# Expert part of a two-block transformer kernel: dot product first and row sum last in each VectorE step, the split ahead of the pair's weight on ScalarE, six buffers for gathered rows

### What does this kernel compute?

```
expert = e1 * N_KEYS + e2                                   # [token, head, 16]
gate = softmax(best)
act  = gelu(einsum('thkd,td->thk', u_tab[expert], xc))      # one dot product of 1024 per pair
out  = einsum('thk,thkd->td', gate * act, v_tab[expert])    # one weighted row per pair
```

### Which lines change?

The dot product of step i moves to the head of VectorE's step and the row sum of the same pair (no longer of the step before) to its end. On ScalarE the pair's weight moves from the end of the step to right behind the split of unit i+3. Two `UV` buffers are added, at places that hold other tiles until the gates and the early activations are made, so gathers 3 and 4 are issued together, and the wait for the saved activations moves from the first load of them to before gather 5. The test that orders chunk loads and gathers loses its `+ 1`. 90 pairs instead of 88 lie in the first stretch (then 38 of the last 72 steps have one instead of 40). Three semaphores (`keys_in`, `bias_tables`, `lam_in`) become one, `tables_in`, which the four loads on ScalarE's queue raise by 16 each, in program order; the two new buffers have a semaphore each.

```diff
-DOT_FUSED = 88
+DOT_FUSED = 90
...
-UV_RING = 4
+UV_RING = 6
...
-        UV = [at(kb, f"UV{j}", [P, 2 * D]) for j, kb in enumerate((112, 48, S + 50, S + 58))]
+        UV = [at(kb, f"UV{j}", [P, 2 * D]) for j, kb in enumerate((112, 48, S + 50, S + 58, S + 70, 104))]
...
@@ GpSimd: chunk_in, and the loop that issues the gathers
                 if q >= LATE:
-                    if q == LATE:
-                        for x in range(2):
-                            pool.wait_ge(act_saved[x], 32 * EARLY)
                     pool.dma_start(act_in[q % 2][:], act_dram[q - LATE]).then_inc(act_back[q % 2], 16)
...
             chunk_in(1)
-            gather(3)
+            for n in range(3, 5):
+                gather(n)
+            for x in range(2):
+                pool.wait_ge(act_saved[x], 32 * EARLY)
+            gather(5)
             q = 2
-            for n in range(4, NS):
-                while q < CHUNK_ROUNDS and weigh_step(RING * (q - 1) - 1) <= DOT_STEP[n - UV_RING] + 1:
+            for n in range(UV_RING, NS):
+                while q < CHUNK_ROUNDS and weigh_step(RING * (q - 1) - 1) <= DOT_STEP[n - UV_RING]:
                     chunk_in(q)
                     q += 1
                 gather(n)
...
@@ ScalarE: the loop over the steps
             for i in range(STEPS):
                 hi_ahead(act, R_F + i // RING, i % RING)
+                if i in DOT_AT:
+                    pair_weight(DOT_AT[i])
                 if i and ORDER[i - 1][0] == "up":
                     act_up(ORDER[i - 1][1])
                 for n in WEIGH_AT.get(i, ()):
                     act_w(n)
-                if i in DOT_AT:
-                    pair_weight(DOT_AT[i])
...
@@ VectorE: the loop over the steps
             for i in range(STEPS):
+                if i in DOT_AT:
+                    dot(DOT_AT[i])
                 lo_ahead(dve, R_F + i // RING, i % RING)
...
-                if i - 1 in DOT_AT:
-                    gathered(DOT_AT[i - 1])
                 if i in DOT_AT:
-                    dot(DOT_AT[i])
+                    gathered(DOT_AT[i])
...
@@ TensorE and VectorE: waits on the tables
-                    pe.wait_ge(keys_in, 16)
+                    pe.wait_ge(tables_in, 16)
-            pe.wait_ge(bias_tables, 32)
+            pe.wait_ge(tables_in, 48)
-            dve.wait_ge(lam_in, 16)
+            dve.wait_ge(tables_in, 64)
```

More of the change, by code:

```diff
@@ L369, in build @@
         bias_mm, bias_out = sem("bias_mm"), sem("bias_out")
-        lam_in, lam_exp = sem("lam_in"), sem("lam_exp")
-        keys_in, bias_tables, relb_made = (
-            sem("keys_in"), sem("bias_tables"), sem("relb_made"))
+        lam_exp = sem("lam_exp")
+        tables_in, relb_made = sem("tables_in"), sem("relb_made")
         out_done = sem("out_done")
@@ L1258, in _ @@
             swish(6)
-            act.dma_start(SK[:], sub_keys).then_inc(keys_in, 16)
+            act.dma_start(SK[:], sub_keys).then_inc(tables_in, 16)
             act.dma_start(crow1[:], bass.AP(c_rows.tensor, D, [[0, P], [1, D]])).then_inc(crow_in, 16)
@@ L1401, in _ @@
                        lambda k: MOD2[:, k:k + 1], hi=rhk)
-            act.dma_start(hotz[:], bias_hot).then_inc(bias_tables, 16)
-            act.dma_start(relb[0:BUCKETS, :], rel_bias).then_inc(bias_tables, 16)
+            act.dma_start(hotz[:], bias_hot).then_inc(tables_in, 16)
+            act.dma_start(relb[0:BUCKETS, :], rel_bias).then_inc(tables_in, 16)
             for n in range(8):
@@ L1437, in _ @@
             act_post(act, tl, 0, 1, 7, 5)
-            act.dma_start(lb_sb[:], bass.AP(b_lambda.tensor, 0, [[0, P], [1, 256]])).then_inc(lam_in, 16)
+            act.dma_start(lb_sb[:], bass.AP(b_lambda.tensor, 0, [[0, P], [1, 256]])).then_inc(tables_in, 16)
             act.wait_ge(lam_exp, 1)
```

### Where does the old version spend its time?

One profiled execution on the slowest core, in us unless ns is written; L12 is line 12 of the kernel. 1 busy time (PEld: TensorE's weight loads), 2 busy tenths in 40 slices (PEclk: granted clock), 3 DMA queues, 4 the chain that ended last, 5 costly groups with the idle time before them and its releaser, 6 DMA issues.

```text
span 3490.7 us, 44837 instructions
## 1 busy us (share of the span) xinstructions
PE 3191.2 (91%) x15685; PEld 2585.4 (74%) x15685; DVE 2470.1 (71%) x4554; ACT 1428.9 (41%) x2461; POOL 264.4 (8%) x237
## 2 busy tenths in 40 slices
PE   7998989899889998898889998788999989889998
PEld 4775557698889987777767776556888866578886
DVE  5998985789979767777777776775756666564344
ACT  5336654343334433333333334464423246533232
POOL 0000000000000122222222210000000000000000
PEclk9999999999999999999999999899999989999999
DMA  5242224533457788888888874721466522113222
GB/s 232 99 136 67 91 76 154 199 110 118 148 159 219 224 306 299 299 306 305 312 321 329 336 281 154 143 68 67 137 195 192 186 70 85 49 63 106 97 97 78
DMA packets 150569, 603.33 MB, mean 173 GB/s; under 512 B 16077, under 2 KB 25421, under 8 KB 133103
## 3 DMA queue, kind: packets, MB, share of 16 engines
q1 hardware_dynamic: 98208, 363.13, 30.2%
q0 software_dynamic: 34528, 207.11, 17.2%
q10 hardware_dynamic: 17646, 30.64, 3.4%
HBM read 549.95 MB, written 50.86 MB: 172 GB/s over the span
## 4 chain that ended last, share of the span: by engine, by line
PE 45%; DVE 31%; ACT 9%; issue 8%; DVEq 3%; DMA 2%; ACTq 0%; PEld 0%; PEldq 0%; SPq 0%; POOL 0%; POOLq 0%
PE ps L425 12%; PE ps L427 12%; PE ps L426 12%; ACT w_hi L403 6%; DVE w_lo L408 4%; DVE UV L2122 4%; DVE Y L2131 3%; DMA mod_in<-w_modr 2%; DVE WL L2113 2%; DVE wf L2106 2%; DVE mod_in L1450 2%; DVE nmax L1956 1%; DVE f_sb L1891 1%; PE ps L2748 1%; DVE A L2082 1%
## 5 line engine op out<-in xcount | busy, mean ns | idle before, releaser
L408 DVE TENSOR_TENSOR w_lo<-raw,w_hi 128x1024 fp32r<-128x1024 f32 x535 | 655.3, 1225 | 475.8 <-ACT w_hi L403 470.4
L425 PE MATMUL ps<-RH,w_hi 128*128 128x512 f32 (+1 forms) x2464 | 926.3, 376 | 62.6 <-DVE RL L530 39.3
L426 PE MATMUL ps<-RL,w_hi 128*128 128x512 f32 (+1 forms) x2464 | 911.6, 370 | 0.0
L427 PE MATMUL ps<-RH,w_lo 128*128 128x512 f32 (+1 forms) x2464 | 911.4, 370 | 0.0
L403 ACT ACTIVATE w_hi<-raw 128x1024 fp32r<-128x1024 f32 x535 | 562.6, 1052 | 411.4 <-PE ps L427 342.2
L425 PEld LDWEIGHTS ps<-RH,w_hi 128*128 128x128 f32 x2464 | 468.2, 190 | 145.3 <-issue 68.9
L426 PEld LDWEIGHTS ps<-RL,w_hi 128*128 128x128 f32 x2464 | 467.9, 190 | 59.7 <-issue 2.2
L427 PEld LDWEIGHTS ps<-RH,w_lo 128*128 128x128 f32 x2464 | 467.4, 190 | 58.7
L2711 PE MATMUL ps<-w_hi,WH 128*128 128x512 f32 x768 | 316.3, 412 | 77.6 <-DVE WL L2113 74.9
L2712 PE MATMUL ps<-w_lo,WH 128*128 128x512 f32 x768 | 306.4, 399 | 0.0
L2713 PE MATMUL ps<-w_hi,WL 128*128 128x512 f32 x768 | 306.0, 398 | 0.0
(11 more groups left out here) (389 smaller groups left out, 4209.5 us busy)
## 6 DMA issues: line engine op xcount, KB each, us to landing
raw<-w_all SPq DMA_DIRECT2D x536, 512.0 KB
mod_in<-w_modr SPq DMA_DIRECT2D x128, 512.0 KB, 4.3
peer_gate_scratch<-Gs POOLq DMA_DIRECT2D x12, 2048.0 KB, 12.1
GL<-peer_gate_scratch POOLq DMA_DIRECT2D x32, 768.0 KB, 6.2
act_scratch<-act_out ACTq DMA_DIRECT2D x72, 192.0 KB, 2.3
act_in<-act_scratch POOLq DMA_DIRECT2D x18, 768.0 KB, 8.1
mod_up<-w_mods SPq DMA_DIRECT2D x4, 2048.0 KB, 18.8
Tb<-bias_row_scratch POOLq DMA_DIRECT2D x32, 256.0 KB, 3.1
```

What stands on the lines that cost most here:

```text
L408: nc.vector.tensor_tensor(w_lo[j][:], raw[j][:], w_hi[j][:].bitcast(F32), ALU.subtract).then_inc(lo_done, 1)
L425: nc.tensor.matmul(out_ap, w_hi[slot][:, k, :], rh, start=start and x == 0, stop=False)
L426: nc.tensor.matmul(out_ap, w_hi[slot][:, k, :], rl, start=False, stop=False)
L427: last = nc.tensor.matmul(out_ap, w_lo[slot][:, k, :], rh, start=False, stop=stop and x == n - 1)
```

### What were the times without the change?

| | |
|---|---|
| median of three runs | 3491.92 us |
| profiled execution | 3492.39 us, span 3490.7 us |
| TensorE busy | 3191.2 us, 91% |
| VectorE busy | 2470.1 us, 71% |
| ScalarE busy | 1428.9 us, 41% |
| GpSimd busy | 264.4 us, 8% |
| mean granted TensorE clock | 0.968 |
| chain that ended last | PE 45%, DVE 31%, ACT 9%, issue 8% |
| DMA | 603.33 MB, mean 173 GB/s |

### What was predicted before the run?

It took the VectorE-ScalarE ring to bound the expert part: 876.49 us now, 759.0 for TensorE alone, a 117.5 us bound less 9 for waits, gain 108.5. Forecast 3384 us; own range 3372 to 3400, 8 in 10 3370 to 3424.

### What happened to the run time?

Faster: a run takes 3.3% less time than it did.

The changed kernel takes 3374.7 us (median of four runs, 3369.17 to 3377.19) against 3490.74 for the kernel before beside it: ratio 0.9667, 95% interval 0.9651 to 0.9684. The forecast was 3384. The profiled execution took 3372.93 us with a span of 3371.3.

The account below looks back on a forecast made before the run.

Parts of the forecast that it names:

- The ring: Expert part: VectorE and ScalarE wait on each other in a loop; a dot-product step takes 5.58 us, 4.03 VectorE's own.
- Point (1): ScalarE: split of unit i+3 ahead of the pair's weight removes VectorE's 1.55 us wait before `w_lo`.
- Point (2): VectorE's new order: weight made beside `w_lo` and `wf`/`WL`; VectorE's 4.05 us step falls under TensorE's mean 4.155.
- the 9 us left for waits: Expert part: allowance for remaining waits at the unit 110 hand-over and in the second stretch, taken off the 117.5 us bound.
- The margin of 0.6 us: Second stretch: `WL` still ready in time by 0.6 us when two steps with pairs meet.
- Points (3) to (5): 90 instead of 88 first-stretch pairs, six buffers with earlier gathers, three semaphores merged into one: nothing each.
- DMA: Expert part: DMA can follow at 352 and 354 GB/s; rival that it becomes the bound, 10%, 3429 us.
- the plateau of the earlier trace rows: Highest DMA rate shown with gathers, weights and chunks together, 421 GB/s at share 1.03; taken as what DMA can give.
- the 354 and the 0.95: Second stretch: 354 GB/s expected after the change; sign to look for, DMA share 0.95 or more at about 352 GB/s.
- The reading 302/0.83 = 364: First stretch: pessimistic DMA rate at a full share, 364 GB/s, said to just suffice; left for the range.
- The slower rival: Expert part: late gathers, held up by busy VectorE at GpSimd's issue, delay `w_lo`, `WL` and TensorE; 3537 us, 3%.
- The clock: TensorE's low clock, about 16 us of the first stretch, goes with the gaps; if it stayed at 0.97, 14 us more.

Follow-up runs that it names:

- experiment 1: Kernel before with only ScalarE's order changed, the pair's weight right behind the split; four buffers, 88 pairs: 3541.75 us, ratio 1.0152.
- experiment 2: Kernel before with only VectorE's order changed, dot product at the head, row sum at the end; four buffers, 88 pairs: 3390.06 us, ratio 0.9715.
- experiment 3: Kernel before with both new orders, but four `UV` buffers and 88 pairs: 3373.44 us, ratio 0.9676.
- experiment 5: Changed kernel with 88 instead of 90 pairs in the first stretch: 3375.48 us, ratio 0.9669 to the kernel before.
- experiment 6: Changed kernel with the old order on both engines and 88 pairs, six buffers kept: 3491.65 us, ratio 0.9998 to the kernel before.
- experiment 8: Changed kernel with one of three products left out in the expert part's units, losing precision: 3294.99 us, ratio 0.9440 to the kernel before.
- experiment 7: Kernel before with both new orders, but two `UV` buffers and 88 pairs: 3481.84 us, ratio 0.9971.

### Why was the prediction right?

**The ring.** Right. Experiments 1 and 2 part it: what decides is the dot product's place on VectorE. With it at the end, the weight and the split stood in line behind it in both of the orders tried on ScalarE (experiment 1 made it worse); at the head, both run beside other work. Read as a loop, though, VectorE's order is what it was: `w_lo`, `wf`, row sum, dot product, in the earlier trace rows and in the timeline after alike. What moved is which step's pair the last two belong to. The dot product of pair i now comes before `w_lo` of unit i+3 instead of behind it, so a whole VectorE step lies between it and the `w_lo` that waits for the split behind the pair's weight. Putting the weight of pair i behind the split of the next step on ScalarE, with VectorE as before, should open the ring in the same way; no run tried it.

**Point (1), ScalarE's order.** The text said that the wait of 1.55 us goes because the split stands ahead of the weight. That isn't true of ScalarE's order alone, and VectorE's alone brings most of it. The weight's move by itself is a loss of 51 us, and beside VectorE's it brings 15.5, all in the second stretch. The step was attributed wrongly, its sum was not.

**Point (2), TensorE as the next bound.** Right, more exactly than I dared. Units of 4.18, 4.12 and 4.08 us follow each other in nearly all places; the sum of units was forecast as 759.0 and came out at 759.73. The term that was mis-sized is the 9 us left for waits: they were 0.7. The hand-over around unit 110 cost some 0.3 us (units of 4.25 and 4.22 us instead of 4.08) and the tight second stretch nothing. The margin of 0.6 us where two pair steps meet was real: `WL` was ready 0.69 us or more ahead of its unit, except in the first units behind the hand-over, where the least was 0.20. With an allowance of 1 the forecast would have been 3376. The other 2.6 us by which the profiled execution came out below its forecast are the earlier start of the part, which the forecast had no say in.

**Points (3) to (5).** Right, nothing each (experiments 3, 5, 6). The wait before gather 5 was 12.1 us rather than "a few", and hidden all the same. That the six buffers are needed for the new order was wrong: three do. Their lead of 25 us is used for nothing.

**DMA.** Right to go by the plateau of the earlier trace rows. The first stretch after moves 457 x 362 = 165 MB instead of 161, since 89 gathers of 1.05 MB are issued in it instead of 85, and experiment 8 gets 413 GB/s. The second stretch moves 340 GB/s at a share of 0.89, below the 354 and the 0.95 that the text looked for. The reading 302/0.83 = 364 as a ceiling is refuted by the 413: here a busy share below one could not be scaled to a highest rate.

**The slower rival.** GpSimd's wait for a VectorE instruction is as short as the earlier trace rows made it. In experiment 8 VectorE hardly pauses, and GpSimd's instruction for a gather still takes no longer:

```profile
L804 POOL DMA_INDIRECT UV<-w_uv,pair_i x128: 932/1676/1892, 1204.8 to 1847.1; - x128
```

Least, median and most in ns; before it was 935, 1678 and 1892. The seam between two instructions is enough here. Of the Trainium skill's rule ("SBUF — State Buffer", section "Who interferes with whom") the trace shows the wait for the instruction in flight, and no more than that one. What brings late gathers about is a short lead (experiment 7), and even there the kernel was no slower than before.

**The clock.** With the gaps gone the granted clock is 1.00 over 760 us, and in experiment 8, where TensorE waits again, it is 0.96 in the first stretch. The Trainium skill's rule ("TensorE: Matmul & The Clock Gate", section "The HAM clock gate") that idleness brings the low clock back agrees. But the prediction read the earlier trace rows as "right behind a wait", and it isn't:

```profile
1508.84 0.50 PE L2711 MATMUL ps<-w_hi,WH 128*128 128x512 f32 x1 [2.60 <-DVE WL L2113]
...
1509.64 0.39 PE L2711 MATMUL ps<-w_hi,WH 128*128 128x512 f32 x1
...
1511.32 0.63 PE L2713 MATMUL ps<-w_hi,WL 128*128 128x512 f32 x1
...
1513.75 0.40 PE L2713 MATMUL ps<-w_hi,WL 128*128 128x512 f32 x1
```

After the wait of 2.60 us TensorE first worked at a granted clock of 1.00, and only from 1510.10 to 1513.50 at 0.51, the lower of its two levels, while it never paused. Here the price of a wait came on top of it, in the busy time behind it.

### What carries over to other kernels?

When no engine is full, write down the ring with its instructions in order for each engine, and ask where the one that others wait for stands; turning round two instructions in an in-order queue only helps if it takes one out of the ring, and a loop's order is cyclic. Put the producer of a small side result a whole step ahead of the instruction that stands in line behind it on the other engine: here at the head of the step, its consumer at the end. Then sum the next engine from the distances of starts: such a sum, 759.0 for TensorE and 400 for VectorE in the first stretch, was met within 1 us. Where a step's time holds a wait, as the 3.8 us of the second stretch did, it was not (300 against 279.00).

Size a buffer ring by the measured landing time against the lead, and credit it with what the consumer runs ahead: with one use in some 5 us, three buffers and landings of 9.1 us in the median left 18 us of waits in all, which the units ahead took, and two buffers, with 7.3 us in the median, left 163 us, which they did not.

### What did the runs show of the hardware?

Gathers of 1 MB landed in 9.4 us in the median in the changed kernel (5.9 to 22.5), at 362 and 340 GB/s, and in 6.4 in experiment 1, at 285 and 298, where the same work is spread over 927 us; experiment 7 lies between, 7.3 us at 305 and 318. So the landing time grew well below the highest rate. A rate of 413 GB/s was held for 400 us with gathers of 8 KB rows, chunk loads and weight loads together.
